# Feed-forwards of a hybrid decoder layer: gate and up products in Strassen's seven-product form, then a separate down phase

**Trace summary.** How to read it: one execution, slowest core, us unless ns; L and a number is a source line. 1 busy time by engine, 2 the same in 40 slices (tenths; PEclk the granted TensorE clock), 3 DMA queues, 4 the chain that set the end, 5 groups by cost and what they waited for, 6 DMA issues and landing times.

```text
span 2128.8 us, 31958 instructions
## 1 busy us (share of the span) xinstructions
PE 2046.9 (96%) x12627; PEld 1968.8 (92%) x12627; DVE 1030.6 (48%) x2060; ACT 551.6 (26%) x893; POOL 120.9 (6%) x139
## 2 busy tenths in 40 slices
PE   6899999999999999989999888999999999999996
PEld 3699999999999999889899878999999999999996
DVE  4753344244334424556756775634433443344336
ACT  2612111111211111255546553311121112111213
POOL 3100000000000000111204221000000000000000
PEclk7899999999999999999999989999999999999999
DMA  9332222221222122043343424111121112111102
GB/s 352 106 93 81 68 83 65 69 79 49 86 62 86 61 69 79 1 120 99 99 109 100 109 81 125 60 40 40 39 59 39 39 39 59 39 39 39 59 1 85
DMA packets 204050, 160.15 MB, mean 75 GB/s; under 512 B 5378, under 2 KB 177273, under 8 KB 203977
## 3 DMA queue, kind: packets, MB, share of 16 engines
q1 hardware_dynamic: 203821, 159.16, 24.7%
q10 hardware_dynamic: 164, 0.09, 0.0%
HBM read 153.43 MB, written 5.91 MB: 75 GB/s over the span
## 4 chain that ended last, share of the span: by engine, by line
PE 84%; DVE 8%; ACT 3%; issue 2%; DMA 2%; POOL 1%; SPq 1%; POOLq 0%; DVEq 0%; ACTq 0%
PE bank L386 80%; DVE tmp L1075 1%; PE bank L392 1%; DVE mwl L1060 1%; DMA ai<-in_w_ada 1%; POOL tmp L1005 1%; DVE hl L1095 1%; DVE yst L1212 1%; DVE xT L1122 1%; PE bank L403 1%; DMA ws<-in_w_ffn_up 1%; ACT mwh L749 0%; PE bank L618 0%; PE bank L613 0%; ACT wh L749 0%
## 5 line engine op out<-in xcount | busy, mean ns | idle before, releaser
L386 PE MATMUL bank<-hh,wh 128*128 128x384 f32 (+1 forms) x2112 | 694.8, 329 | 1.9 <-DVE wl L1060 1.4
L386 PE MATMUL bank<-hl,wh 128*128 128x384 f32 (+1 forms) x2112 | 691.4, 327 | 0.0
L386 PE MATMUL bank<-hh,wl 128*128 128x384 f32 (+1 forms) x2112 | 691.0, 327 | 0.0
L386 PEld LDWEIGHTS bank<-hh,wh 128*128 128x128 f32 x2112 | 397.7, 188 | 21.3 <-issue 18.6
L1149 DVE TENSOR_TENSOR tmp<-tmp,bank 128x384 f32<-128x384 f32 x132 | 70.3, 532 | 711.3 <-ACT tmp L793 711.3
L386 PEld LDWEIGHTS bank<-hl,wh 128*128 128x128 f32 x2112 | 397.6, 188 | 0.4 <-issue 0.2
L386 PEld LDWEIGHTS bank<-hh,wl 128*128 128x128 f32 x2112 | 397.4, 188 | 0.0
L793 ACT ACTIVATE tmp<-bank 128x384 f32<-128x384 f32 x132 | 62.6, 474 | 1177.7 <-PE bank L386 1177.6
L1122 DVE SCALAR_TENSOR_TENSOR xT<-bank,ada,xT 128x384 f32<-128x384 f32 (+1 forms) x552 | 310.8, 571 | 101.8 <-PE bank L386 99.4
L386 PE MATMUL bank<-ah,wh 128*128 128x384 f32 (+1 forms) x1056 | 346.4, 328 | 4.5 <-DVE al L1151 2.3
L386 PE MATMUL bank<-al,wh 128*128 128x384 f32 (+1 forms) x1056 | 344.5, 326 | 0.0
(11 more groups left out here) (174 smaller groups left out, 1490.4 us busy)
## 6 DMA issues: line engine op xcount, KB each, us to landing
ws<-in_w_ffn_up SPq DMA_DIRECT2D x88, 512.0 KB, 4.9
ws<-in_w_in SPq DMA_DIRECT2D x51, 512.0 KB, 4.0
ws<-in_w_ffn_down SPq DMA_DIRECT2D x44, 512.0 KB, 4.4
ai<-in_w_ada SPq DMA_DIRECT2D x7, 2048.0 KB, 18.0
ws<-in_w_out SPq DMA_DIRECT2D x24, 512.0 KB, 3.9
aws<-in_w_ada SPq DMA_DIRECT2D x44, 256.0 KB, 3.0
tmp<-in_w_ada SPq DMA_DIRECT2D x44, 256.0 KB, 4.2
out_y_p<-yst SPq DMA_DIRECT2D x8, 512.0 KB, 2.6
```

Source lines behind the costliest of these rows:

```text
L386: mm = pe.matmul(out, l(k), r(k), start=(k == 0 and a == 0), stop=(k == depth - 1 and a == 2))
```

**Timings so far.**

- time, median of 3 runs: 2128.28 us (2126.79 to 2128.85)
- profiled execution, its own time: 2130.71 us
- span of its profile: 2128.8 us
- TensorE busy (matmul): 2046.9 us, 96%
- VectorE / ScalarE / GpSimd busy: 1030.6 / 551.6 / 120.9 us
- chain that ended last: 84% TensorE, 8% VectorE
- DMA, mean: 75 GB/s, 160.15 MB

**Reference program.**

```python
def swiglu(h, w_up, w_down):
    g, u = jnp.split(h @ w_up, 2, axis=-1)
    return (jax.nn.silu(g) * u) @ w_down

ada = jax.nn.silu(c) @ w_ada + b_ada                      # w_ada: 1024 x 9216
sh1, sc1, g1, shm, scm, gm, sh2, sc2, g2 = [a[:, None, :] for a in jnp.split(ada, N_ADA, axis=-1)]
h = modulate(rms_norm(x, ln1), sh1, sc1)
x = x + 0.5 * g1 * swiglu(h, w_f1_up, w_f1_down)          # w_up: 1024 x 5632, w_down: 2816 x 1024
h = modulate(rms_norm(x, ln_mix), shm, scm)
u, q, k, v, glr, og = split_in(h @ w_in)
...
x = x + gm * mix
h = modulate(rms_norm(x, ln2), sh2, sc2)
x = x + 0.5 * g2 * swiglu(h, w_f2_up, w_f2_down)
...
y = rms_norm(x, ln_final)
```

**Patch.** The gate and up product is taken as a 2 x 2 block product: the weights of 128 hidden features as gate and up by two halves of the 1,024 input features, the activations as two halves of the input features by two token parts. The 1,088 tokens are two halves of two parts of 272. Strassen's form takes seven block products where eight were; the seven combinations of the activations are built and split once per feed-forward (`xo`, 14 tiles of 4 x 272 columns and as many remainders), and those of the weights on GpSimd in each visit of 128 hidden features. A matmul has 272 columns; a visit has 7 x 2 x 4 x 3 = 168 of them, where 144 of 384 or 320 columns did the same before (48 for a chunk). VectorE combines the seven products out of PSUM, and the activation of each visit is stored to HBM.

After the 22 visits the down product runs chunk by chunk, 512 outputs at a time: six passes of 22 steps, each step 12 matmuls, which sum in PSUM over all hidden features; the activation of a chunk is loaded from HBM and split, and the down weights are loaded and split anew for each chunk. The residual is added once per pass. Four conditioning units come before the first visit and the other 14, each loaded as one piece, in the steps of the first down phase. The last norm of the second feed-forward takes tokens 544 to 1,087 together. Final norms of the first two chunks run inside the last passes.

```diff
-AU_FIRST = NAU - NB
+AU_FIRST = 4
+ADA_AT = (8, 13, 17)
+ADA_LOAD = ((5, 7, 15), (1, 6, 14))
...
+        def half_combine(eng, half, n):
+            y = y_of(half)
...
+            out, a, b = ((3, 3, 1), (1, 1, 0), (0, 3, 0), (2, 2, 0))[n]
+            eng.tensor_tensor(y[:, out], y[:, a], y[:, b], ALU.add if n == 2 else ALU.subtract).then_inc(s_T, 1)
...
+            def down_loads(which):
...
+                for s in range(NSTEP):
+                    p, k = divmod(s, NF)
...
+                    sp.dma_start(down_raw(s), down[P * k:P * (k + 1), 512 * (p % 2):512 * (p % 2 + 1)]).then_inc(d_w[s % 4], 16)
+                    if chunk_act(s) is not None:
...
+                        sp.dma_start(araw[:, na % 4, 0:CHN[c]], hidden[P * ka:P * (ka + 1), CH0[c]:CH0[c] + CHN[c]]).then_inc(d_a[na % 4], 16)
+                    if which == 0 and k in ADA_LOAD[p > 0] and AU_FIRST + 3 * p + ADA_LOAD[p > 0].index(k) < NAU:
...
+                        sp.dma_start(down_ada(u)[:, :, :], ada_unit(AU_FIRST + u)).then_inc(s_aD[u % 2], 16)
...
-                    for half in range(2):
-                        bank = ps[2 * (u % 2) + half][:, 0:CHN[c]]
-                        s = 2 * f + half
-                        mm = split_product(bank, whi(s), wlo(s), lambda k: hh[:, k, sl], lambda k: hl[:, k, sl], KT)
-                    mm.then_inc(s_up[which], 1)
...
+            def up(which, blk, f, j, first):
...
+                s = WSLOT[j]
+                for h in range(2):
+                    if first:
+                        pe.wait_ge(x_lo[h], NPR * which + SPLIT_AT[j] + 1)
+                    out = pair(j)[:, h, :]
+                    for k in range(4):
+                        for a, (w, x) in enumerate(((woh, 0), (woh, 1), (wol, 0))):
+                            mm = pe.matmul(out, w[:, s, P * k:P * (k + 1)], x_operand(h, j, x)[:, k, :],
+                                           start=(k == 0 and a == 0), stop=(k == 3 and a == 2))
+                mm.then_inc(s_m, 1)
...
+            def down(which):
+                for s in range(NSTEP):
...
+                    for m in range(4):
+                        for a, (l, x) in enumerate(((woh, 0), (woh, 1), (wol, 0))):
+                            mm = pe.matmul(ps[4 * (p % 2) + m][:, 0:n], l[:, down_slot(s), P * m:P * (m + 1)], ahl[:, k, x, 0:n],
+                                           start=(k == 0 and a == 0), stop=(k == NF - 1 and a == 2))
+                    mm.then_inc(d_m, 1)
...
+            def combine_g(blk, f):
...
+                gp.tensor_tensor(st[:, 0, :], ws[:, 2 * f, 0:512], ws[:, 2 * f + 1, 0:512], ALU.subtract).then_inc(s_S, 1)
...
+            def combine(blk, f, n):
...
+                out, kept = ((post[:, 0], pp[:, 0]), (pp[:, 1], pp[:, 0]), (pp[:, 2], pp[:, 1]), (pp[:, 0], pp[:, 2]),
+                             (pp[:, 1], pp[:, 1]), (post[:, 1], pp[:, 2]), (pp[:, 1], pp[:, 1]))[n]
+                dve.tensor_tensor(out, kept, pair((1, 2, 3, 4, 4, 5, 6)[n]), ALU.add).then_inc(s_c, 1)
...
+            norm_factor(Q_F2 + 2)
+            half_scale(3, 0, 4)
+            x_low(3, 0)
+            half_scale(3, 4, KT)
+            x_low(3, 1)
+            x_low(3, 2)
+            for n in range(4):
+                half_combine(dve, 3, n)
+            x_low(3, 3)
+            every_visit(dve, 1, visits)
+            down(1)
```

More of the change, by code:

```diff
@@ L123, in __call__, with until, every_visit @@
         self.eng.wait_ge(self.sem, self.n if self.base is None else self.base + self.n)
+def until(eng, sem, blk, per, plus):
+    b, base = blk
+    if isinstance(b, int):
+        if per * (b + base) + plus > 0:
+            eng.wait_ge(sem, per * (b + base) + plus)
+    else:
+        eng.wait_ge(sem, b * per + (per * base + plus))
+def every_visit(eng, which, body):
+    body(which, 0)
+    with eng.Fori(1, NB - 1) as b:
+        body(which, b)
+    body(which, NB - 1)
 def program(nc, i, o):
@@ L148, in program @@
         coef = sb("coef", [P, 3, KT, 9])
[L150 to L165, removed]
+        csT = sb("csT", [P, KT, 32])
@@ L166, in program @@
+        rt = sb("rt", [P, 2, NS])
+        with ExitStack() as up:
+            xo = sb("xo", [P, 2, NPR, 2, 4, HB], F32R, up)
+            woh = sb("woh", [P, 4, 512], F32R, up)
+            wol = sb("wol", [P, 4, 512], F32R, up)
+            ws = sb("ws", [P, 4, D], F32, up)
+            st = sb("st", [P, 2, 512], F32, up)
+            post = sb("post", [P, 2, 2, HB], F32, up)
+            pp = sb("pp", [P, 3, 2, HB], F32, up)
         with ExitStack() as start:
-            xin = sb("xin", [P, NX // 3, D], F32, start)
+            ai1 = sb("ai1", [P, KT, AU], F32, start)
@@ new lines, in program @@
+            sb("pad2", [P, 256], F32, start)
+            ai0 = sb("ai0", [P, KT, AU], F32, start)
+            sb("pad3", [P, 2, D], F32, start)
+            aev0 = sb("aev0", [P, AU], F32, start)
+            sb("pad4", [P, 2 * D - AU], F32, start)
+            xinC = sb("xinC", [NS, D], F32, start)
+        with ExitStack() as halves:
+            sb("pad5", [P, 2 * 8 * HB], F32, halves)
+            y0 = sb("y0", [P, 4, 4, HB], F32, halves)
+            sb("pad6", [P, 8 * 8 * HB], F32, halves)
+            y1 = sb("y1", [P, 4, 4, HB], F32, halves)
@@ L171, in program @@
+        with ExitStack() as down:
+            aev1 = sb("aev1", [P, AU], F32, down)
+            sb("pad7", [P, 8 * HB - AU], F32, down)
+            araw = sb("araw", [P, 4, CMAX], F32, down)
+            aiD0 = sb("aiD0", [P, KT, AU], F32, down)
+            sb("pad8", [P, 1280], F32, down)
+            ahl = sb("ahl", [P, NF, 2, CMAX], F32R, down)
+            aiD1 = sb("aiD1", [P, KT, AU], F32, down)
         with ExitStack() as end:
+            lnf = sb("lnf", [P, D], F32, end)
+            rsf = sb("rsf", [P, 9, 8], F32, end)
+            sqd = sb("sqd", [P, 512], F32, end)
+            sb("pad9", [P, 2104], F32, end)
@@ new lines, in down_ada, with ada_step, ada_banks, final_at @@
+        def down_ada(n):
+            return (aiD0, aiD1)[n % 2]
+        def ada_step(which, p, k):
+            u = 3 * p + ADA_AT.index(k) if which == 0 and p >= 0 and k in ADA_AT else NAU
+            return u if AU_FIRST + u < NAU else None
+        def ada_banks(p, n):
+            b = 4 * ((p + 1) % 2) + 2 * (n % 2)
+            return ps[b], ps[b + 1]
+        def final_at(which, p, k):
+            return 3 * (p // 2 - 1) + (9, 13, 17).index(k) if which == 1 and p in (2, 4) and k in (9, 13, 17) else None
@@ L270, in cols, with final_bank, next_visit @@
+        def final_bank(t, a):
+            return ps[((4, 5), (6, 7), (4, 5))[t % 3][a] if t < 6 else 2 * (t - 6) + a]
         def cols(w, c0):
             return w[:, c0:c0 + P].rearrange("(k p) n -> p k n", p=P)
[L273 to L280, removed]
         def ada_unit(u):
             return i["w_ada"][:, AU * u:AU * (u + 1)].rearrange("(k p) n -> p k n", p=P)
+        def next_visit(blk, f):
+            return (blk, 1) if f == 0 else ((blk[0], blk[1] + 1), 0)
@@ L307, in ffn_tiles @@
-            def ffn_tiles(up, down, base, b, adas=None):
-                srcs = []
-                for f in range(FB):
-                    for half in range(2):
[L312 to L320, removed]
-                        sp.dma_start(o["pool_s"][0, :, 0:HALO - TSEQ, :], i["state_pool"][0, :, TSEQ:HALO, :]).then_inc(s_cp, 16)
-                if adas is not None:
-                    if adas == "start":
-                        sp.wait_ge(n_v, 3)
-                    for k in range(KT):
-                        load_ada(b * KT + k, k % 4,
-                                 i["w_ada"][P * k:P * (k + 1), bass.ds(b * AU + AU_FIRST * AU, AU)])
@@ new lines, in store_act, with visits @@
+            def store_act(blk, f):
+                b = blk[0]
+                dst = hidden[bass.ds((b - 1) * (FB * P) + P * f, P), :].rearrange("p (h t n) -> p h t n", h=2, t=2)
+                until(sp, s_ap, blk, 4, 2 * f - 2)
+                for t in range(2):
+                    sp.dma_start(dst[:, :, t, :], post[:, t]).then_inc(s_aout[t], 16)
+            def visits(which, b):
+                up = (i["w_ffn1_up"], i["w_ffn2_up"])[which]
+                blk = (b, NB * which)
+                first = isinstance(b, int) and b == 0
+                for f in range(FB):
+                    if first and which == 1:
+                        sp.wait_ge(m_wsp, NU)
+                        if f == 1:
+                            sp.wait_ge(g_s0, NSEQ)
+                            for j in range(2):
+                                sp.dma_start(o["gla_s"][0, :, 2 * j:2 * j + 2, :, :].rearrange("s h d e -> (h d) s e"),
+                                             S0[:, j, :, :]).then_inc(m_st, 16)
+                            sp.wait_ge(m_x, KT * NC)
+                    elif first and f == 1:
+                        sp.dma_start(o["pool_s"][0, :, 0:HALO - TSEQ, :], i["state_pool"][0, :, TSEQ:HALO, :]).then_inc(s_cp, 16)
```

(225 more changed lines are left out.)

1018 lines of the change are left out of this document (576 added, 442 removed).

**Forecast.** The prediction took both feed-forwards to be bound by TensorE, so fewer matmul columns save time: 2128 - 110 (gate and up) + 22 (second entry) + 15 (load waits) = 2055 us, range 2025 to 2095.

**Outcome.** The edit saved 3.0% of the run time.

The kernel with the change takes 2065.15 us (median, 2061.72 to 2067.94) against 2128.57 us: a ratio of 0.9703, with a 95% interval of 0.9686 to 0.9719. That is 63 us less, where 73 were forecast. The profiled execution has a span of 2059.9 us (before 2128.8); it is the shortest of the four runs.

What follows compares the result with a forecast made beforehand.

Steps and rivals of the forecast that it cites:

- The price of the short matmul: Gate and up products: a matmul of 272 columns put at 0.126 us, from 0.43 ns a column and a small constant.
- 55 us of saving per feed-forward: Gate and up products: 521 us per feed-forward become 466 with 22 visits of 168 short matmuls; 110 us over both.
- strongest rival: Gate and up matmuls: weight loading can't keep up, 0.142 us each, about 2165 us; any slower time had chance 0.07.
- The entry of the second feed-forward: Upper token half prepared only after the last mixing product, eleven VectorE passes of about 1.3 us among it: 22 us lost.
- The start, taken as even: Before the first product: fewer conditioning units against more splitting, taken to cancel, no time booked.
- Waits on the conditioning loads: Fourteen 2 MB loads share a queue with down weights only four steps of 2.1 us ahead: 15 us of waits.

**Why the prediction was right in direction and 10 us too low.**

**The main cause of the measured outcome.** The feed-forwards were bound by TensorE, and the change takes an eighth of the gate and up columns away at nearly the old price per column. A visit of 128 hidden features takes 21.19 us where the same products took 23.68; over both feed-forwards that is 110 us. A full eighth would be 130 us, but 168 matmuls of 272 columns stand where 144 longer ones did, and each costs about 13 ns beyond its columns. With one of the seven products done twice, and nothing else changed, the kernel took 2197.96 us, 133 us more than with the change, which is the full price of the added matmuls (1,056 at 0.126 us). So the saving is the product itself. Without it the rest of the change, shorter matmuls, two phases and a trip through HBM included, is a loss of 71 us against the old kernel's 2127 in the same comparison.

**The price of the short matmul: right.** The prediction took 0.126 us for a matmul of 272 columns, from the spacings of 384 and 320 columns in the trace before, and 55 us of saving per feed-forward; measured were 0.126 and 54.8. Its strongest rival, weight loading that can't keep up with shorter matmuls (0.142 us each, 2165 us in all; by its own sums the gain is gone at 1,041 us / 7,392 = 0.141), didn't happen: each of the 7,392 matmuls has its own weight load, and in the second feed-forward TensorE ran at full clock without a gap through 443 us. The Trainium skill (TensorE: Matmul & The Clock Gate, section LDWEIGHTS) puts a weight load at columns / 1.2 ns; for 128 columns that is an estimate of 107 ns, below the spacing, and the trace agrees in so far as 0.126 us was reached. The trace's records give a load a length of 188 ns; since a load and a matmul came every 126 ns, these lengths overlap and say nothing of the rate.

**The entry of the second feed-forward: the wait right, the clock left out.** The prediction said that the upper token half can be normed, combined and split only after the last mixing product, and took 22 us. From the last mixing product to the end of the first visit the kernel took 50.7 us instead of 21.2: 29.5 us. Of these, 21.7 us are waits of TensorE, close to the 22 booked. The rest is mainly 6 us that its matmuls took longer between the waits, at a mean granted clock of 0.76, for which the prediction had no term.

**The start, taken as even: the step that failed.** The prediction weighed fewer conditioning units before the first product against more splitting, and booked nothing without working it out. The first product does start earlier, at 59.9 instead of 73.0 us. But the first visit then takes 47.4 us, 26.2 more than at full rate (20 of them waits, 6 slower matmuls): a net loss of 13 us. The three conditioning units that left the start also come back in the down phase, where they take TensorE about 8 us (for each unit 16 matmuls that take 1.85 us together and 8 that take 0.79 us). The same preparation, handed from engine to engine, as at the second entry had been left unpriced here, for two token halves instead of one.

**What the entries are made of.** The two entries, each up to the end of the first visit, give back 56 of the 110 us: 42 us of waits, 12 us of slower matmuls, 1.5 us of norm sums. With the low remainders of the activations left out (21 VectorE passes of 1.3 us, 27 us of work) the kernel took 2056.65 us, 8.5 less; with the combinations and most of GpSimd's sample columns left out too, 2038.97 us, 26 less; with ScalarE's shifts left out on top, 2038.40 us, no less. So a little under half of the loss is shown to come from work of VectorE and GpSimd, and no engine alone is its price: each tile goes from VectorE (scale) to GpSimd or ScalarE (shift), ScalarE (high part) and VectorE (remainder). A relieved engine exposes its neighbour: with the shifts left out, VectorE's eight scalings of 0.7 us take nearly the time that eight shifts had taken. Of the 30 us that stay with the remainders, combinations and sample columns left out, about 21 are waits and 8 slower matmuls. How the waits divide among the norm's sum and factor, the scalings, and the high and weight splits, no run shows.

**Waits on the conditioning loads: the cause right, the late load another, about half as large.** The prediction took 15 us for 14 loads of 2 MB in one queue with the down weights, which run only four steps ahead. With an eighth of each load the kernel took 2056.51 us: 8.6 us less, most of it at the start of the phase. But the down weights were hardly late there: in the 88 us from its start on ScalarE waited 1.6 us for them and 25.5 us for the activation loads from HBM, which share the queue. The Trainium skill (DMA: Bandwidth & Descriptors, section Queues, rings and completion order) says that descriptors of a ring are consumed in ring order, by which a large load would hold up the small ones issued behind it; the measured 8.6 us agree with that. They don't prove it: the small loads also move less, and the DMA engines' share in those 40 us fell from 0.95 to 0.73, so plain lack of bandwidth isn't ruled out.

**Terms not forecast.** The end is 5.4 us shorter, with more of the final norms now inside the down passes, and mixing is 2.9 us longer. All else in the feed-forwards changed by about a microsecond in sum. That is a balance and not an absence: in the first, three conditioning units more (8 us) and 9 us of waits in the down phase, 7 of them at its start, stand against 12 us in which TensorE was idle in its 836 us before, with some 4 us not traced. In the second, the down phase begins with 2.8 us of waits, which come from the trip through HBM too; from 1790 to 2000 us TensorE is busy throughout, so the threefold loading and splitting of down weights is hidden there. In sum the profile shows 110 - 56 + 13 + 5 - 3 = 69 us, with about 1 us left over; the medians show 63. That the forecast came within 10 us is in part luck. Start and entries came out 20 us dearer than booked. Against that, the 15 us booked for the conditioning loads hardly show in the sum, since idle time of the old kernel went in exchange, and the end gave 5 us that nobody had booked.

**What to carry to other kernels.**

Where TensorE sets the time, fewer columns are worth their spacing, read from the distance of starts; that held here down to 272 columns with a weight load for each, and one added product told that it did. What an algebraic saving needs prepared must be priced at every entry as a relay of engines with TensorE waiting, not as one engine's work, and with the slower matmuls after each wait: here the two took half of the gain. Taking work from the engine that the wait names shows the engine behind it, so remove the parts in steps.

**What the runs showed of the hardware.**

The cost of a matmul beyond its columns was about 13 ns at all three sizes: at a granted clock of 1.00, the 2.4 GHz level, 272 columns would need 113.3 ns at one column a clock and took 126, 320 would need 133.3 and took 146, 384 would need 160 and took 173.6, each with its own weight load. At the slower spacing after the waits, which fits the 1.2 GHz level, no such extra shows: 272 columns would need 226.7 ns and took 227. And an interrupted TensorE cost more than its idle time: in the stretches of the first visits the granted clock was 0.78 and 0.77, with TensorE busy in 29 of 49 and 31 of 53 us, and beside 42 us of idle time the slower matmuls there cost 12 us.
